# Banks 6 and 7 taken in turn, accumulators finished jointly or in mid-row, and the branch sums moved to GpSimd

**Profiler page.** How to read it: one execution, slowest core, us unless ns; L and a number is a source line. 1 busy time by engine, 2 the same in 40 slices (tenths; PEclk the granted TensorE clock), 3 DMA queues, 4 the chain that set the end, 5 groups by cost and what they waited for, 6 DMA issues and landing times.

```text
span 3275.1 us, 50656 instructions; the slowest of 8 cores (3260.5 to 3275.1 us)
## 1 busy us (share of the span) xinstructions
PE 3064.3 (94%) x18596; PEld 1473.1 (45%) x18596; DVE 1341.7 (41%) x2804; ACT 1145.7 (35%) x1719; POOL 238.0 (7%) x370
## 2 busy tenths in 40 slices
PE   3899999888898999999999999999788899999998
PEld 1344444434444444444444444454344444444443
DVE  2332316466554442322253232356655435332325
ACT  3301015247666641110161101353576654401013
POOL 1000001021000000000000000011110000000000
PEclk8999999889999999999999999999899999999999
DMA  9436265502112553352523512170031144422202
GB/s 209 65 60 98 46 97 145 120 1 53 46 27 59 111 90 53 66 88 46 96 39 65 84 26 52 65 176 27 17 70 33 27 123 72 71 46 39 39 7 103
DMA packets 55759, 225.77 MB, mean 69 GB/s; under 512 B 9696, under 2 KB 16032, under 8 KB 50080
## 3 DMA queue, kind: packets, MB, share of 16 engines
q0 software_dynamic: 37472, 152.80, 28.3%
q1 hardware_dynamic: 18048, 69.74, 6.5%
HBM read 341.73 MB, written 25.17 MB: 112 GB/s over the span
## 4 chain that ended last, share of the span: by engine, by line
PE 87%; DVE 5%; issue 3%; ACT 2%; DMA 2%; DVEq 0%; POOL 0%; ACTq 0%; POOLq 0%; SPq 0%
PE ps L270 77%; PE ps L520 4%; PE ps L537 2%; ACT arena L642 2%; PE ps L303 1%; DVE arena L859 1%; DMA hs<-hT 1%; DMA arena<-ada_w 1%; DVE hT L859 1%; PE ps L523 1%; PE ps L289 1%; DVE arena L869 1%; DVE hT L869 0%; DVE imp L869 0%; ACT nT L642 0%
## 5 line engine op out<-in xcount | busy, mean ns | idle before, releaser
L270 PE MATMUL ps<-nT,arena 128*128 128x512 bf16 x7424 | 1661.4, 382 | 70.8 <-ACT nT L642 25.3
L642 ACT ACTIVATE arena<-ps 128x512 f32<-128x512 f32 (+8 forms) x1112 | 777.9, 731 | 1773.8 <-PE ps L270 1597.3
L270 PEld LDWEIGHTS ps<-nT,arena 128*128 128x128 bf16 x7424 | 721.7, 98 | 939.1 <-issue 105.0
L270 PE MATMUL ps<-arena 128*128 128x512 bf16 (+1 forms) x3840 | 814.3, 369 | 6.3 <-DVE hT L869 4.4
L859 DVE TENSOR_TENSOR arena<-arena,ps 128x512 bf16<-128x512 f32 x352 | 242.0, 687 | 974.9 <-PE ps L270 954.6
L270 PEld LDWEIGHTS ps<-arena 128*128 128x128 bf16 (+1 forms) x3840 | 363.4, 98 | 419.3 <-issue 8.6
L869 DVE SCALAR_TENSOR_TENSOR hT<-ps,der,hT 128x512 f32<-128x512 f32 x448 | 336.2, 750 | 368.7 <-PE ps L270 368.2
L537 PEld LDWEIGHTS ps<-hT,arena 128*128 128x128 bf16 x3296 | 160.8, 98 | 126.3 <-issue 29.4
L537 PE MATMUL ps<-hT,arena 128*128 128x65 bf16 x3296 | 176.1, 194 | 9.1 <-DVE hT L859 9.0
L520 PE MATMUL ps<-arena,hT 128*128 128x512 bf16 x560 | 175.6, 379 | 0.5
L642 ACT ACTIVATE nT<-arena,modT,der 128x512 bf16<-128x512 f32 x192 | 145.7, 804 | 34.0 <-DVE arena L859 33.5
(11 more groups left out here) (98 smaller groups left out, 1293.5 us busy)
## 6 DMA issues: line engine op xcount, KB each, us to landing
arena<-ffn_w_in POOLq DMA_DIRECT2D x88, 512.0 KB, 6.3
arena<-mixw POOLq DMA_DIRECT2D x80, 512.0 KB, 7.1
arena<-ada_w POOLq DMA_DIRECT2D x72, 512.0 KB, 7.8
arena<-ffn_w_out POOLq DMA_DIRECT2D x8, 2048.0 KB, 19.7
hs<-hT SPq DMA_DIRECT2D x8, 2048.0 KB, 9.0
hT<-hs SPq DMA_DIRECT2D x8, 2048.0 KB, 11.6
hT<-x SPq DMA_DIRECT2D x4, 2048.0 KB, 22.5
arena<-c_rope SPq DMA_DIRECT2D x16, 512.0 KB, 6.0
```

Source lines behind the costliest of these rows:

```text
L270: ins = e.matmul(out, lhsT=lhsT, rhs=rhs, start=(i == 0), stop=(i == len(pairs) - 1))
L642: e.activation(out=out, in_=in_, func=func, **kw).then_inc(*done("act_done", *names))
```

**Timings so far.**

| What | us |
|---|---|
| median of the runs (lowest) | 3279.57 (3277.87) |
| profiled execution, time and span of its slowest core | 3277.06, 3275.1 |
| TensorE busy | 3064.3 (94% of the span) |
| VectorE, ScalarE, GpSimd busy | 1341.7, 1145.7, 238.0 |
| TensorE idle in 700 to 740 (40 less 28.44 busy), granted clock 0.79 | 11.6 |
| TensorE idle in 740 to 860 (120 less 99.6 busy), clock 1.00 | 20.4 |
| TensorE idle in 860 to 1100 (240 less 211.9 busy) | 28.1 |
| one sum of branches on VectorE, float32 result / bfloat16 result | 0.44 / 0.56 |

**Reference program.**

```python
# 8 heads in 2 groups of 4; S = 2048, head size 64, blocks of 128 queries
s_c = einsum('bsghd,bngd->bsghn', qr, kc) * scale          # against 127 compressed keys
p_c = softmax(where(m_c, s_c, NEG)) * m_c
o_cmp = einsum('bsghn,bngd->bsghd', p_c, vc)
imp = einsum('bsgn,nj->bsgj', sum(p_c, axis=3), overlap)   # importance of 32 key blocks
_, sel_idx = top_k(where(forced, FORCE, where(valid, imp, -FORCE)), 16)
# o_sel: softmax attention over the 16 selected blocks of 64 keys
# o_win: softmax attention over the last 512 keys
o = g[..., 0:1] * o_cmp + g[..., 1:2] * o_sel + g[..., 2:3] * o_win
y_b = u * (w @ layernorm(v) + bs)                          # gated spatial product
merged = sigmoid(zga) * (y_a @ proj_a) + sigmoid(zgb) * (y_b @ proj_b)
h = h + gate * (merged @ w_out)
```

**Change tried.** The compressed scores, compressed values, penalties and transposes, and the fill units too, take banks 6 and 7 in turn. The compressed scores of row 1 are made after the spatial product instead of within it, the first two exponentials of scores are taken before the attention loop, and the scaling of the gates comes earlier on VectorE. The accumulators change banks (window 5, selection 4). Each of rows 0 to 7 finishes both in joint operations, and the other rows finish the window branch when its last value product is issued, in mid-row, and the selection branch at the row's end. (The bound r < 8 counts rows, not query blocks.) GpSimd makes the two additions that join the branches.

```diff
--- before.py
+++ after.py
@@ -185,6 +185,8 @@
         der = [sb(f"der{l}", [128, 3, 16], F32) for l in range(2)]
         rden = [sb(f"rden{i}", [128, 4], F32) for i in range(3)]
         coef = [sb(f"coef{i}", [128, 4], F32) for i in range(3)]
+        rdacc = sb("rdacc", [128, 8], F32)
+        cfacc = sb("cfacc", [128, 8], F32)
         imp = sb("imp", [128, 32], F32)
         impf = sb("impf", [128, 32], F32)
         imp2 = sb("imp2", [128, 32], F32)
@@ -464,7 +466,6 @@
                         on.wait_ge(*point("vev", l, 15))
                         on.wait_ge(*point("vones", l))
                         cmp_scores(l, 0)
-                        cmp_scores(l, 1)
                         scores(l, 0)
                         scores(l, 1)
                     if tq + 2 < 16:
@@ -477,11 +478,12 @@
                         ins = e.matmul(spatial_out(b, g), lhsT=vtok_buf(tq)[:, g * 64:(g + 1) * 64], rhs=wsT[:, g, :],
                                        start=True, stop=True)
                     ins.then_inc(*done("pe_done", ("filled", "sv", l, tq)))
+                cmp_scores(l, 1)
 
             def cmp_scores(l, a):
                 qt, g = divmod(a, 2)
                 ncq = min(NCMP, 8 * qt + 7)
-                b = bank(7 if a == 1 else 6, "cs", l, a)
+                b = bank((6, 7), "cs", l, a)
                 on.wait_ge(*point("moved", l, query_pair(qt // 4, g)))
                 matmuls(PS(b, 0, ncq), [(kcT[:, g, 0:ncq], queries_of(qt, g))], "cs", l, a)
 
@@ -489,7 +491,7 @@
                 qt, g = divmod(a, 2)
                 ncq = min(NCMP, 8 * qt + 7)
                 w = 65 if qt < 8 else 97
-                b = bank(7 if a == 1 else 6, "cv", l, a)
+                b = bank((6, 7), "cv", l, a)
                 on.wait_ge(*point("ce", l, a))
                 for hh in range(4):
                     ins = e.matmul(PS(b, 0, 128, hh * 128, hh * 128 + w), lhsT=eb[0:ncq, hh * 128:(hh + 1) * 128],
@@ -497,12 +499,12 @@
                 ins.then_inc(*done("pe_done", ("filled", "cv", l, a)))
 
             def penalties(l, a):
-                b = bank(6, "sp", l, a)
+                b = bank((6, 7), "sp", l, a)
                 on.wait_ge(*point("selpen", l, a))
                 e.transpose(PSB(b, 0, 96, 0, 128), selpen[:, 0:96], identb[:]).then_inc(*done("pe_done", ("filled", "sp", l, a)))
 
             def back(l, r):
-                b = bank(7, "ya", l, r)
+                b = bank((6, 7), "ya", l, r)
                 on.wait_ge(*point("yab", l, r))
                 for j in range(2):
                     ins = e.transpose(PSB(b, 0, 128, j * 128, (j + 1) * 128), yab[:, r % 2, j * 128:(j + 1) * 128], identb[:])
@@ -529,8 +531,8 @@
                 first = kts[0] == (max(0, qt - 4) if br == 2 else 0)
                 last = kts[-1] == qt
                 if first:
-                    bank(4 if br == 2 else 5, "acc", l, r, br)
-                ba = 4 if br == 2 else 5
+                    bank(3 + br, "acc", l, r, br)
+                ba = 3 + br
                 on.wait_ge(*point("p", l, i))
                 for j, kt in enumerate(kts):
                     for hh in range(4):
@@ -542,7 +544,7 @@
                 ins.then_inc(*done("pe_done", *names))
 
             def attend(l):
-                fill = itertools.chain(query_units(l, (2, 3), (0, 1), (7,)), merge_units(l, 0, (7,)))
+                fill = itertools.chain(query_units(l, (2, 3), (0, 1), (6, 7)), merge_units(l, 0, (6, 7)))
                 cmp_values(l, 0)
                 cmp_values(l, 1)
                 for i, (r, j, n, br, kts) in enumerate(STEPS):
@@ -747,7 +749,8 @@
                     if tq == 14:
                         act(gates, gates, AF.Tanh, ("gt", l), scale=0.5)
                         cmp_exp(l, 0)
-                        cmp_exp(l, 1)
+                    if tq == 15:
+                        exps(l, 0)
                     on.wait_ge(*point("vn", l, tq))
                     on.wait_ge(*point("pow", l, tq))
                     if tq >= 2:
@@ -757,6 +760,8 @@
                         vgelu(tq + 2)
                     if tq < 12:
                         ugelu(tq % 4, tq // 4 + 1)
+                cmp_exp(l, 1)
+                exps(l, 1)
 
             def cmp_exp(l, a):
                 ncq = min(NCMP, 8 * (a // 2) + 7)
@@ -765,27 +770,28 @@
                     on.wait_ge(*point("ce", l, a - 1))
                 act(ea[0:ncq, :], PS(bank_of("cs", l, a), 0, ncq), AF.Exp, ("drained", "cs", l, a), scale=0.125)
 
+            def exps(l, i):
+                w = len(STEPS[i][4])
+                on.wait_ge(*point("filled", "s", l, i, w - 1))
+                if i >= 3:
+                    on.wait_ge(*point("pv", l, i - 3))
+                else:
+                    on.wait_ge(*point("ybt", l, 11 if i < 2 else 15))
+                names = [("p", l, i)] + [("drained", "s", l, i, j) for j in range(w)]
+                b = 2 * (i % 2)
+                act(exp_buf(i)[:, 0:w * 512], psum[:, b * 512:(b + w) * 512], AF.Exp, *names, scale=0.125)
+
             def attend(l):
                 def back(r):
                     qt, g = divmod(r, 2)
                     on.wait_ge(*point("filled", "ya", l, r))
                     act(ya(qt // 4)[:, 2 * g:2 * g + 2, (qt % 4) * 128:(qt % 4 + 1) * 128],
-                        PSB(7, 0, 128, 0, 256).rearrange("p (j t) -> p j t", j=2), AF.Copy, ("drained", "ya", l, r), ("yat", l, r))
-
-                def exps(i):
-                    w = len(STEPS[i][4])
-                    on.wait_ge(*point("filled", "s", l, i, w - 1))
-                    if i >= 3:
-                        on.wait_ge(*point("pv", l, i - 3))
-                    else:
-                        on.wait_ge(*point("ybt", l, 11 if i < 2 else 15))
-                    names = [("p", l, i)] + [("drained", "s", l, i, j) for j in range(w)]
-                    b = 2 * (i % 2)
-                    act(exp_buf(i)[:, 0:w * 512], psum[:, b * 512:(b + w) * 512], AF.Exp, *names, scale=0.125)
+                        PSB(bank_of("ya", l, r), 0, 128, 0, 256).rearrange("p (j t) -> p j t", j=2), AF.Copy, ("drained", "ya", l, r), ("yat", l, r))
 
                 fill = itertools.chain(query_units(), merge_units(l, 0))
                 for i, (r, j, n, br, kts) in enumerate(STEPS):
-                    exps(i)
+                    if i >= 2:
+                        exps(l, i)
                     if i - 1 in CS_AT:
                         cmp_exp(l, CS_AT[i - 1])
                     if i - 1 in BACK_AT:
@@ -1027,6 +1033,9 @@
                 for tq in range(16):
                     if tq + 1 < 16:
                         layernorm(tq + 1)
+                    if tq == 14:
+                        on.wait_ge(*point("gt", l))
+                        ts(gates, gates, 0.5, ALU.mult, ("gat", l), s2=0.5, op1=ALU.add)
                     tmp = av(94 * KB, 2 * KB, F32).rearrange("p (j t) -> p j t", j=4)
                     on.wait_ge(*point("filled", "sv", l, tq))
                     if tq:
@@ -1055,6 +1064,8 @@
                             on.wait_ge(*point(f"im{hh - 1}", l, a))
                             stt(imp[:], bo3[:, hh, 65:97], rden[0][:, hh:hh + 1], imp[:], ALU.mult, ALU.add, (f"im{hh}", l, a))
                     on.wait_ge(*point("co0", l, a))
+                    if a >= 4:
+                        on.wait_ge(*point("yab", l, a - 4))
                     tt(yatok(a), bo3[:, :, 0:64], coef[0][:].unsqueeze(2).broadcast_to([128, 4, 64]), ALU.mult,
                        ("drained", "cv", l, a), ("imp", l, a))
                     if qt < 8:
@@ -1079,32 +1090,30 @@
                     qt, g = divmod(a, 2)
                     on.wait_ge(*point("filled", "sp", l, a))
                     on.wait_ge(*point("qin23", l))
-                    e.tensor_copy(out=queries_of(qt, g)[64:96], in_=PSB(6, 64, 96, 0, 128).unsqueeze(1).broadcast_to([32, 4, 128])).then_inc(
+                    e.tensor_copy(out=queries_of(qt, g)[64:96], in_=PSB(bank_of("sp", l, a), 64, 96, 0, 128).unsqueeze(1).broadcast_to([32, 4, 128])).then_inc(
                         *done("vec_done", ("drained", "sp", l, a), ("qpen", l, a)))
 
-                def acc_out(r):
+                def branch_out(r, brs):
+
                     qt, g = divmod(r, 2)
-                    acc = {br: PS(4 if br == 2 else 5).rearrange("p (h c) -> p h c", h=4) for br in (2, 1)}
-                    for br in (2, 1):
+                    k0, k = brs[0] - 1, len(brs)
+                    acc = psum[:, (4 + k0) * 512:(4 + k0 + k) * 512].rearrange("p (b h c) -> p b h c", b=k, h=4)
+                    rd = rdacc[:].rearrange("p (b h) -> p b h", b=2)[:, k0:k0 + k, :]
+                    cf = cfacc[:].rearrange("p (b h) -> p b h", b=2)[:, k0:k0 + k, :]
+                    gate = gates[:, qt, :].rearrange("p (g h b) -> p g b h", g=2, h=4)[:, g, k0 + 1:k0 + 1 + k, :]
+                    tmp = brs_tmp[:, k0:k0 + k, :, :]
+                    for br in brs:
```

(78 more changed lines are left out.)

**After the run.** Run time went up by 2.7%.

The changed kernel takes 1.0269 times the time of before (95% interval 1.0228 to 1.0310), which is slower by 2.7%. Its profiled execution took 3369.34 us (span 3367.5 us on its slowest core) against 3277.06 us (3275.1 us). In some executions of any kernel the cores of one half of the chip have a lower granted clock and take longer; the medians over all runs (3373.62 and 3291.37 us) hold such runs, and the ratios and times used here leave them out.

A forecast was written before the change was run, and what follows sets the result against it. TensorE was taken to set the end almost everywhere, so only its attention idle time could be gained: -6 -11 +14 -5 +2 = -6 us a layer, -12 us, 3268 us; likeliest 3262 us, 8 in 10 between 3228 and 3294.

The forecast's parts named there:

- mid-row finish of the window branch: Attention rows: an earlier emptied accumulator, with about 1 us less VectorE work a row, shortens every queue; likeliest 3262 us.
- The start: Start of attention: second compressed score moves away, first exponentials and gates move ahead; 6 us a layer gained.
- Waits of the units that share bank 7: Rows 16 to 31: two banks in turn remove most waits for VectorE (8.7 us) and ScalarE (5.6 us), about 11 us.
- The wait behind the compressed values: Projection two places behind the compressed values waits some 1.8 us in 14 rows; 14 of 25 us counted as new.
- The clock: Start of attention: TensorE's granted clock, 0.79 there, stays lower for less time; part of the 6 us a layer.
- The slow case of 3297 us: Compressed-values wait costs its full 25 us and removed waits return only half: about 3297 us; over 2% slower, chance 0.03.
- The sums on GpSimd: Shortest rows: sums take longer than VectorE's 0.42 and 0.56 us, so the transpose waits, 2 us in all.
- slack for the sums: Late rows: three steps of slack for the longer sums on GpSimd, with no cost counted there.
- The early rows: Early rows: the turn and the joint finishing save perhaps 5 us a layer.

**Why the prediction was wrong.**

The forecast was 3262 us, with 3228 to 3294 us as its range and a chance of 3 in 100 for a kernel more than 2% slower. The profiled execution took 3369.34 us, and the ratio to before is 1.0269. **The main cause is the order in which the two banks go round, with the mid-row finish in front of the slow work.** In each of 14 rows a layer a projection or merging unit takes the bank that still holds the compressed values, and TensorE stands still until VectorE has worked through them: 36.1 us in 14 waits in layer 1 on a core whose trace has all matmuls, and a lower clock behind them. Making the transpose ahead of the compressed values, with the same banks, engines and operations, brought the changed kernel from 1.0269 to 0.9947 times the time of before, and that wait to 0.4 us. This cause lies in rows 16 to 31, which became 31.5 and 26.2 us longer in the two layers (medians of the eight cores). **The second cause is the sums on GpSimd, in rows 0 to 15,** which became 18.3 and 18.8 us longer. With fixed banks, putting the sums back on VectorE gave 15.7 and 16.5 us back there; with the turn in place it gave 8.0 and 6.7 us, and what the rest of those rows' loss goes with was not isolated.

**The step that failed is the mid-row finish of the window branch, which the forecast counted only as relief,** for emptying an accumulator early. VectorE takes its operations in order, and the finish stands directly ahead of the compressed values: 0.95 us in one row, at the very time when TensorE waits for what comes behind. With the turn as the only change a wait was 1.87 us; with the rest of the change it was 2.58 us; and with the window finished one step later it was 1.90 us, and the ratio fell from 1.0269 to 1.0188. Two more terms failed beside it, the clock and the sums. Term by term:

- **The start: right in kind, two thirds of its size.** It was to give 6 us a layer. From the first spatial product to the first value product it gave about 4 us on each of the eight cores, in both layers (from 62.7 to 58.8 us or so).
- **Waits of the units that share bank 7: right, about as sized.** They were to shrink by 11 us a layer. From 860 to 1095 us those for VectorE's merging work (8.7 us) disappeared, and those for ScalarE went from 5.6 to 2.9 us.
- **The wait behind the compressed values: right for the turn alone, too small for the change.** It was said to be 1.8 us in 14 rows, 25 us, and 14 us of that were counted, as the rest would replace other waits. With the turn alone it was 26.2 us in 14 waits, and TensorE's idle time in rows 16 to 31 rose by 2.4 and 3.6 us a layer; the two terms together, -11 and +14, say 3 us. With the whole change it was 36.1 us in either layer, and the idle time in those rows rose by 13 and 14 us.
- **The clock: counted as a gain at the start, with no term behind it.** In rows 16 to 31 the granted clock was 1.00 on all eight cores before, and 0.91 in layer 1 and 0.94 in layer 2 on all eight after the change. TensorE was busy 18.7 and 11.7 us longer in these rows, more in layer 1 than it idled longer. The slow case of 3297 us had no term for that either, so both the likeliest case and the range were too low.
- **The sums on GpSimd: one part right, the larger part missing.** The forecast put them at 2 us a layer, by waits of the transposes in the shortest rows. All waits ahead of transposes went from 6.1 to 7.7 us in layer 1 and from 5.7 to 7.4 us in layer 2, so that part was right. What it overlooked is that GpSimd's masks now stand behind the sums in its order: 13.4 us of waits for them in layer 1, 10.4 us of it in rows 0 to 15. With fixed banks, moving the sums cost about 1% (1.0144 against about 1.005), and rows 0 to 15 took 125.2 us instead of 109.5 us in layer 1. Under the turn, putting them back on VectorE brought 1.0269 to 1.0235 only, with intervals that overlap. The forecast gave rows 16 to 31 slack for the sums, and that was right: with the sums put back they became 2.8 us shorter in one layer and 4.6 us longer in the other.
- **The early rows: no gain.** The turn and the joint finishes were to save 5 us a layer there. With fixed banks and the sums on VectorE, which leaves the joint finishes, rows 0 to 15 took 109.5 and 108.3 us, where they took 108.1 and 107.6 us before; with the turn alone they took 110.8 and 110.9 us.

The parts do not add up. The turn alone gave 1.0054, the rest of the change with fixed banks 1.0144, both together 1.0269, 0.7 points over the sum of the two. The excess is in rows 16 to 31: the turn alone made them 5.9 and 9.1 us longer, the finishes alone (fixed banks, sums on VectorE) 8.6 and 9.2 us, and both (turn, sums on VectorE) 28.7 and 30.8 us. With the turn and the sums on GpSimd, but the window finished one step later, they became 13.6 and 12.7 us longer, no more than the two parts together. So the excess hangs on the place of the mid-row finish. How it divides between idle time and clock was not isolated.

**What to carry to other kernels.**

When a bank joins a turn, write down who takes it next after each holder, and compare the time in which the holder is drained with the work that lies between. Here the drain was 2.3 us of small dependent operations on VectorE, and the next large matmul group came two places later. Whether the second bank helped was a matter of two calls: the changed kernel stood at 1.0144 with fixed banks, at 1.0269 with the turn and the compressed values first, and at 0.9947 with the turn and the transpose first. "Perfetto Trace Analysis" in the Trainium skill (Optimizing Tensor Performance, Matmuls) advises to let independent matmul groups rotate through different banks, so that one is emptied beside the next group's matmuls. The runs agree only where the order fits: 1.0269 with the compressed values first, and 0.9947 with the transpose first.

On an engine that works in order, early work is not free work: ask what stands right behind it and who waits for that. It holds for the window finish ahead of the compressed values on VectorE, and for the sums ahead of the masks on GpSimd, which was busy for only 7% of the kernel before.

When a kernel has short rows and long ones, read them apart. One ratio hid two causes here, the sums in rows 0 to 15 and the order of the banks in rows 16 to 31.

**What the runs showed of the hardware that was not expected.**

- **A like amount of idle time went with a lower clock where it came in longer pieces.** On core 5, in rows 16 to 31 of layer 1, the changed kernel with fixed banks had TensorE idle for 34.9 of 265.8 us at a granted clock of 1.00, and the kernel with the turn alone for 32.9 of 267.7 us at 0.97. The largest group of waits was 13.8 us in 10 in the first and 26.2 us in 14 in the second. Over both layers and all cores the clock in these rows was 1.00 before and with the transpose first, 0.97 to 1.00 with fixed banks, 0.94 to 0.99 in the two kernels with waits of 1.9 us for the compressed values, and 0.91 to 0.94 in the two with waits of about 2.6 us. This is a relation over eight kernels, and not a separate test of the clock.
- **An addition on VectorE took longer while GpSimd made a mask.** Of the 128 additions that join the branches on VectorE, 98 took 0.41 to 0.43 us. The other 30, all those that began inside a mask of GpSimd and more than 0.1 us ahead of its end, took 0.66 to 0.89 us. One of them, from the kernel before:

```profile
745.32 0.62 POOL L1274 TENSOR_SCALAR_AFFINE_SELECT arena<-arena 31x512 bf16<-31x512 bf16 x1 [6.52 <-PE ps L537]
745.52 0.70 DVE L859 TENSOR_TENSOR yab<-hT 128x256 bf16<-128x256 f32 x1
```

- **GpSimd's additions.** One took 0.72 us with a float32 result and 0.73 us with a bfloat16 one. VectorE took 0.42 and 0.43 us for them where no mask ran, so GpSimd took 1.7 times as long. The 0.44 and 0.56 us of the table of before, and the forecast's 0.56 us, are means that hold the lengthened additions. The Trainium skill's "GPSIMD Engine Reference" (Engine selection) puts two-input elementwise operations at about twice VectorE's time; here it is less, and the measured times are those to use. What cost time was less the additions' length than the masks' place behind them.
